# Summing eight squared slices on VectorE in pairs instead of on GpSimd one by one

### What does this kernel compute?

```python
def rms_norm(x, g):
    xf = x.astype(jnp.float32)
    y = xf * lax.rsqrt(jnp.mean(xf * xf, axis=-1, keepdims=True) + EPS)
    return (y * g.astype(jnp.float32)).astype(x.dtype)

h = rms_norm(x, norm_g[l])
z = h @ w_in[l]
aq, ak, av, ag, bq, bkv, bbg, bg, cu, cg, mg = jnp.split(z, split_at, axis=-1)
...
x = x + merged @ w_out[l]
```

### What does the change do?

The step `ssum` goes from GpSimd's list to VectorE's, in three steps: each adds two squared slices to two others in one operation of 1024 columns, in place, and the last one then adds the two that are left (512 columns) into `rall`. `link` is a helper that makes the engine wait for its own last operation. The squares of slices 4 to 7 now go to buffers 2 and 3 in turn, and wait for the addition that frees them.

```diff
--- before.py
+++ after.py
@@ -42,18 +42,18 @@
     mtr 1
 """
 DVE_ORDER = """
-    split sw 0, x 0, x 1, split sw 1, x 2, split sw 2, x 3, x 4, split sw 3, split sw 4, split sw 5, x 5, x 6, consts, split sw 6,
-    osum, x 7, split sw 7, sums, qs bq, ks sw 0, rdiag, split cmp 0, qn bq, ks sw 1, gates, kn sw 0, ks sw 2, ks sw 3, qtd bq,
-    split cmp 1, kn sw 1, ktd sw 0, kn sw 3, split cmp 2, kn sw 2, ktd sw 1, split cmp 3, split ak 0, ktd sw 2, qs aq, ktd sw 3,
-    split ak 1, qn aq, cmpd 0, cmpd 1, mx 4, ps 4, qtd aq, mx 5, gate ag, split ak 2, ps 5, mx 6, split ak 3, split ak 4, xb 0, ps 6,
-    gate bg, split ak 5, mx 7, ps 7, drain pv0, mx 8, split ak 6, mx 9, gate cg, ps 8, split ak 7, mx 10, ps 9, ps 10, ks ak 0, mx 11,
-    ks ak 1, ps 11, ks ak 2, kn ak 0, ktd ak 0, kn ak 1, kn ak 2, ks ak 3, ktd ak 1, kn ak 3, ktd ak 2, drain ph, ktd ak 3, mx 0, phi2,
-    mx 1, drain pv1, kctr, ps 0, csc, cps, ps 1, ptd 0, ptd 1, mx 2, ps 2, drain pv2, mx 3, ps 3, ptd 2, ptd 3, drain cw, oas, merge 2,
-    oan, merge 1, merge0 0, merge0 1, final 0, final 1
+    split sw 0, x 0, x 1, split sw 1, x 2, split sw 2, x 3, x 4, split sw 3, ssum 0, split sw 4, split sw 5, x 5, ssum 1, x 6,
+    consts, split sw 6, osum, x 7, ssum 2, split sw 7, sums, qs bq, ks sw 0, rdiag, split cmp 0, qn bq, ks sw 1, gates, kn sw 0,
+    ks sw 2, ks sw 3, qtd bq, split cmp 1, kn sw 1, ktd sw 0, kn sw 3, split cmp 2, kn sw 2, ktd sw 1, split cmp 3, split ak 0,
+    ktd sw 2, qs aq, ktd sw 3, split ak 1, qn aq, cmpd 0, cmpd 1, mx 4, ps 4, qtd aq, mx 5, gate ag, split ak 2, ps 5, mx 6,
+    split ak 3, split ak 4, xb 0, ps 6, gate bg, split ak 5, mx 7, ps 7, drain pv0, mx 8, split ak 6, mx 9, gate cg, ps 8,
+    split ak 7, mx 10, ps 9, ps 10, ks ak 0, mx 11, ks ak 1, ps 11, ks ak 2, kn ak 0, ktd ak 0, kn ak 1, kn ak 2, ks ak 3, ktd ak 1,
+    kn ak 3, ktd ak 2, drain ph, ktd ak 3, mx 0, phi2, mx 1, drain pv1, kctr, ps 0, csc, cps, ps 1, ptd 0, ptd 1, mx 2, ps 2,
+    drain pv2, mx 3, ps 3, ptd 2, ptd 3, drain cw, oas, merge 2, oan, merge 1, merge0 0, merge0 1, final 0, final 1
 """
 POOL_ORDER = """
-    ssum 0, ssum 1, ssum 2, ssum 3, ownh, ssum 4, ssum 5, sso, ssum 6, ssum 7, osum, sums, qs bq, ks sw 0, ks sw 1, ks sw 2, ks sw 3,
-    qs aq, xb 1, xpad, ks ak 0, ks ak 1, ptc, ks ak 2, ks ak 3, phi2, oas
+    ownh, sso, osum, sums, qs bq, ks sw 0, ks sw 1, ks sw 2, ks sw 3, qs aq, xb 1, xpad, ks ak 0, ks ak 1, ptc, ks ak 2, ks ak 3,
+    phi2, oas
 """
 
 NCONST = 8 + 1 + 32 + 4
@@ -492,14 +492,6 @@
                     pool.wait_ge(c_in, 16)
                     pool.wait_ge(misc_done, 16)
                     pool.tensor_tensor(ho[:, :, :], xoh[:, :, :], bc(gcol, [P, NK, QH]), ALU.mult).then_inc(ho_done, 1)
-                elif kind == "ssum":
-                    pool.wait_ge(sqx_done, a + 1)
-                    if a == 0:
-                        ins = pool.tensor_copy(rall[:, :], sqx[:, 0, :])
-                    else:
-                        pool.wait_ge(ssum_done, a)
-                        ins = pool.tensor_tensor(rall[:, :], rall[:, :], sqx[:, a % 4, :], ALU.add)
-                    ins.then_inc(ssum_done, 1)
                 elif kind == "sso":
                     pool.wait_ge(sqo_done, 1)
                     link(pool.tensor_tensor(sqo[:, 0:4, :], sqo[:, 0:4, :], sqo[:, 4:8, :], ALU.add))
@@ -587,8 +579,8 @@
                 elif kind == "ssq":
                     act.wait_ge(xw_loaded[part(a)], 16)
                     if a >= 4:
-                        act.wait_ge(ssum_done, a - 3)
-                    act.activation(sqx[:, a % 4, :], xw_of(a)[:, 0:SEQ], ACT.Square).then_inc(sqx_done, 1)
+                        act.wait_ge(ssum_done, (a - 4) // 2 + 1)
+                    act.activation(sqx[:, a if a < 4 else 2 + a % 2, :], xw_of(a)[:, 0:SEQ], ACT.Square).then_inc(sqx_done, 1)
                 elif kind == "sso":
                     act.wait_ge(misc_done, 16)
                     act.activation(sqo[:, :, :], xoh[:, :, :], ACT.Square).then_inc(sqo_done, 1)
@@ -776,6 +768,12 @@
                     dve.wait_ge(hi_done, u + 1)
                     raw = xw_of(k)[:, SEQ:2 * SEQ] if a == "sw" else raw_of(a, k)[1]
                     low(kv_lo[:, u % NUNIT, :], raw, kv_hi[:, u % NUNIT, :]).then_inc(lo_done, 1)
+                elif kind == "ssum":
+                    dve.wait_ge(sqx_done, 4 + 2 * a)
+                    link(dve.tensor_tensor(sqx[:, 0:2, :], sqx[:, 0:2, :], sqx[:, 2:4, :], ALU.add))
+                    if a == 2:
+                        link(dve.tensor_tensor(rall[:, :], sqx[:, 0, :], sqx[:, 1, :], ALU.add))
+                    dve.sem_inc(ssum_done, 1)
                 elif kind == "consts":
                     dve.wait_ge(misc_done, 16)
                     dve.wait_ge(c_in, 16)
@@ -1128,7 +1126,7 @@
                     pe.matmul(tr_bank[:, 0:2], sso2[:, :], ones[:, 0:2], start=True, stop=True)
                     pe.matmul(tr_bank[0:QH, 2:4], sso[:, :], ones[:, 0:2], start=True, stop=True).then_inc(tr_made, 1)
                 elif kind == "sums":
-                    pe.wait_ge(ssum_done, NK)
+                    pe.wait_ge(ssum_done, 3)
                     wait_tr_free(pe, step)
                     for t in range(NT):
                         ins = pe.matmul(tr_bank[:, 2 * t:2 * t + 2], rall[:, t * P:(t + 1) * P], ones[:, 0:2], start=True, stop=True)
```

### What did one profiled run look like?

The page is one execution under the profiler, slowest core; times in us unless marked ns, Lnnn a source line. Parts: engine busy times, 40 slices in busy tenths (PEclk is TensorE's granted clock), DMA queues, the critical chain, the costliest instruction groups (busy, mean ns, idle before and its releaser), DMA issues.

```text
span 218.4 us, 3574 instructions; the slowest of 8 cores (214.5 to 218.4 us)
## 1 busy us (share of the span) xinstructions
PE 194.1 (89%) x1126; PEld 128.0 (59%) x1126; DVE 87.8 (40%) x165; ACT 69.5 (32%) x152; POOL 43.6 (20%) x61
## 2 busy tenths in 40 slices
PE   7269999989999999999999589999999999776773
PEld 7147876846767777665754353454546696423451
DVE  0178994377636567622325462154320001214101
ACT  2394640377130437531227622230410016000100
POOL 5142766566004001300004630100000000100000
PEclk9757999999999999999999999999999999969997
DMA  5999999516969962992499952999959990999911
GB/s 112 260 326 323 363 332 338 206 42 210 303 227 251 296 254 96 309 303 90 183 299 291 341 213 63 314 270 323 330 197 284 294 362 30 294 287 312 350 75 48
DMA packets 8401, 53.49 MB, mean 245 GB/s; under 512 B 1088, under 2 KB 1472, under 8 KB 2368
## 3 DMA queue, kind: packets, MB, share of 16 engines
q1 hardware_dynamic: 7808, 52.47, 75.1%
q10 hardware_dynamic: 576, 0.81, 1.3%
HBM read 53.01 MB, written 0.26 MB: 244 GB/s over the span
## 4 chain that ended last, share of the span: by engine, by line
PE 75%; DMA 12%; DVE 5%; issue 4%; ACT 2%; DVEq 0%; SPq 0%; ACTq 0%
PE PS L1094 10%; PE PS L1098 9%; PE PS L1100 9%; PE PS L1099 9%; PE PS L1048 8%; DMA ring<-wst 8%; PE PS L1246 7%; PE PS L1106 4%; PE PS L1062 4%; DMA xw_sb<-xw 4%; PE PS L1088 2%; PE PS L1228 2%; PE PS L1053 2%; PE PS L1260 2%; PE PS L1057 2%
## 5 line engine op out<-in xcount | busy, mean ns | idle before, releaser
L1098 PE MATMUL PS<-kv_hi,hT_hi 128*128 128x512 f32 x64 | 27.3, 427 | 6.4 <-DVE hT_lo L771 6.4
L1099 PE MATMUL PS<-kv_lo,hT_hi 128*128 128x512 f32 x64 | 26.3, 411 | 0.0
L1100 PE MATMUL PS<-kv_hi,hT_lo 128*128 128x512 f32 x64 | 26.2, 410 | 0.0
L486 POOL TENSOR_SCALAR st<-st 128x4 f32<-128x4 f32 (+3 forms) x12 | 4.4, 366 | 105.4 <-DVE st L937 49.6
L1094 PE MATMUL PS<-ring,ho 128*64 128x512 f32 x96 | 23.0, 602 | 0.0
L1048 PE MATMUL PS<-ring,ho 128*64 128x256 f32 x160 | 19.0, 384 | 0.0
L1098 PEld LDWEIGHTS PS<-kv_hi,hT_hi 128*128 128x128 f32 x64 | 12.7, 198 | 9.7 <-issue 7.0
L918 DVE TENSOR_REDUCE st<-PS 128x1 f32<-128x512 f32 x12 | 8.3, 692 | 21.8 <-PE PS L1196 13.2
L689 ACT ACTIVATE Pr<-PS,st 128x512 f32<-128x512 f32 x12 | 8.2, 686 | 26.9 <-DVE st L918 25.1
L487 POOL TENSOR_TENSOR st<-st,half_pow 128x4 f32<-128x4 f32 (+3 forms) x12 | 15.4, 1285 | 1.8
L1048 PEld LDWEIGHTS PS<-ring,ho 128*64 128x64 f32 x160 | 10.8, 136 | 7.0 <-issue 2.4
(11 more groups left out here) (228 smaller groups left out, 300.6 us busy)
## 6 DMA issues: line engine op xcount, KB each, us to landing
ring<-wst SPq DMA_DIRECT2D x45, 1024.0 KB, 12.0
xw_sb<-xw SPq DMA_DIRECT2D x4, 512.0 KB, 9.5
ring<-xw SPq DMA_DIRECT2D x2, 1024.0 KB, 14.7
misc_sb<-misc SPq DMA_DIRECT2D x1, 800.0 KB, 17.3
late_sb<-late ACTq DMA_DIRECT2D x1, 384.0 KB, 7.4
xr_sb<-xr ACTq DMA_DIRECT2D x1, 256.0 KB, 2.7
out<-acc SPq DMA_DIRECT2D x4, 64.0 KB, 2.0
w_sb<-w ACTq DMA_DIRECT2D x1, 128.0 KB, 8.9
```

What stands on the lines that cost most here:

```text
L1098: pe.matmul(o, s[0], m[0], start=start, stop=False)
L1099: pe.matmul(o, s[0], m[1], start=False, stop=False)
L1100: return pe.matmul(o, s[1], m[0], start=False, stop=stop)
```

### What were the times without the change?

| | |
|---|---|
| time, median of 3 runs | 219.55 us (219.02 to 219.74) |
| the profiled execution | 220.63 us, span 218.4 us on the slowest core (core 7) |
| spans of the 8 cores | 214.5 to 218.4 us |
| busy on core 7 | PE 194.1 us (89%), DVE 87.8 (40%), ACT 69.5 (32%), POOL 43.6 (20%) |
| POOL L501, the additions to rall | x7, 10.0 us busy, mean 1426 ns |
| PE L1098, first projection matmul | idle before it 6.4 us, ended by DVE hT_lo L771 |
| PE in 19 to 30 us | busy 11.00 of 11.00 us, clock 1.00 |
| PE in 13 to 19 us | busy 5.96 of 6.00 us, clock 0.51 |
| PE in 46 to 100 us | busy 53.01 of 54.00 us, clock 1.00 |

### Did it help?

The kernel now needs 1.4% more time.

| | before | after |
|---|---|---|
| time, median of 5 runs | 219.59 us (219.02 to 219.91) | 223.54 us (221.96 to 224.18) |
| ratio | | 1.0143, 95% interval 1.0091 to 1.0194 |
| mean over the 8 cores, from the trace: first projection matmul | 12.80 us | 12.19 us |
| TensorE ready for `sums` | 37.29 us | 36.91 us |
| TensorE's wait there | 0 | 2.21 us |

The change makes the kernel 1.43% slower, about 3.1 us by the ratio; the two medians of the table differ by 3.95 us. The mean span of the 8 cores in the trace grew from 217.0 to 219.2 us, by 2.2 us.

What follows compares the result with a forecast made beforehand. TensorE was taken to bound the stage up to `sums`, with later work following in program order. 219.55 + 2.4 us gave 222.0, or 223.6 with the low clock; 223.2 us was predicted, range 221.2 to 224.8.

Steps and rivals of the forecast that it cites:

- the wait: At `sums`, TensorE ready at 37.6 us idles some 2.9 us until about 40.45, 2.4 us later than before.
- the first two wide additions: In VectorE's list before the last pair: these two 1024-column additions fit into slack.
- the last pair: `ssum 2`, behind `osum` and `x 7` on VectorE: does not fit into slack, starts about 37.85, ends about 40.45 us.
- the durations on VectorE: VectorE's additions: 1.20 us estimated for 1024 columns, from 0.43 us for 256 and 0.68 us for 512.
- The total of about 4.7 us: On VectorE: the work that the moved additions add to it, about 4.7 us.
- the gain at the start: First hT_lo operation on VectorE, no longer overlapped by a GpSimd addition: TensorE starts about 0.5 us sooner.
- the low clock: After TensorE's gap at `sums`: granted clock falls, about 1.6 us lost, somewhat better than even odds.
- the likeliest case: Whole kernel: 223.2 us, between 222.0 us without the low clock and 223.6 us with it.
- the rival end: Stall at `sums` absorbed by shrinking later waits or earlier VectorE, leaving only the 0.5 us start gain: 219.0 us; faster 0.06.

Runs made afterwards that it cites:

- the session on another chip: The kernel after the change, run again unchanged against the kernel before: 222.68 us in its one execution with 8 full-clock cores, against a median of 219.85 us.

### Why was the prediction right, and where its terms were off?

The prediction said 223.2 us (221.2 to 224.8), slower; 223.54 us was measured, a ratio of 1.0143 (1.0091 to 1.0194).

**The main cause.** TensorE, which before had no idle time from its first projection matmul to its step `sums`, now waits there: 2.21 us on average, because `sums` needs the last two additions, and VectorE can make them only behind its step `osum`, which itself waits for TensorE. Behind the wait the granted clock fell to half for 3.4 us on 7 of 8 cores, 1.5 us more on each of these. Less 0.4 us of an earlier arrival, that is 3.15 us at the matmul of the diagonal (47.88 against 44.73 us on average over the cores). With only this pair moved ahead of `osum`, and all other parts of the change kept, the wait fell to 0.62 us and the mean span from 218.92 to 215.36 us, below the 216.51 us of the kernel before (mean spans here and below are, unless said otherwise, those of the cores whose mean granted clock was above 0.94).

**Right: which addition matters.** The prediction found slack for the first two wide additions and none for the last pair. After the change TensorE was busy for 14.00 of 14.00 us from 19 to 33 us on every core, and the first two run from about 18.7 and 23.3 us. In the kernel before, with the operations of that pair added in that place and GpSimd left as it was, TensorE waited 2.62 us and the mean span grew by 3.7 us.

**Right: the durations on VectorE.** 1.20 us was estimated for 1024 columns from those of 256 and 512; the trace has 1.22 us for the last one, and 0.69 us for the 512 columns. The second of the three took 2.28 us on 7 of 8 cores, beside an operation of GpSimd's; it lies in slack and cost nothing. The total of about 4.7 us is more than the prediction's own durations give without the links (3 x 1.20 + 0.68 = 4.28 us); it enters no other number.

**Right in kind, too large: the wait.** 2.9 us were forecast, 2.2 came. Two terms were off. Each `link` was put at 0.36 us, taken from tiny operations; behind the wide ones it showed as 0.11 and 0.26 us of gap (1.22 + 0.11 + 0.69 + 0.26 = 2.28 us against 2.60). And VectorE's `osum` started 0.46 us after the start of TensorE's last `osum` matmul, on all 8 cores, where it was 0.87 us before; the forecast had taken the old distance over.

**Right: the gain at the start.** 0.5 us was forecast from the one VectorE operation that overlapped a GpSimd addition (1.29 instead of 0.75 us). The first matmul came 0.61 us sooner on average, 0.54 us of it by that operation, and TensorE was ready for `sums` 0.39 us sooner. With nothing changed but that overlap, in the kernel before, the operation took 0.75 us on all 8 cores. The Trainium skill, page "SBUF — State Buffer", section "Who interferes with whom", says that a VectorE instruction with two SBUF inputs and a GpSimd instruction that reads SBUF exclude each other, and that the one which starts first keeps the port to its end. This case's traces agree: the GpSimd addition ran from 11.08 to 12.34 us, and the VectorE operation that began at 11.60 ended 0.55 us behind it, at 12.89.

**The clock: right, and underrated.** The prediction gave the low clock somewhat better than even odds and 1.6 us, from one gap late in the kernel with 0.67 behind it. It came on 7 of 8 cores in the first trace and on 8 of 8 in the second, at 1.5 us each. That it is caused by the wait was shown by filling the wait with 8 matmuls whose result is thrown away: the wait's end did not move, the clock stayed at full speed on all 8 cores, the stretch from `sums` to the matmul of the diagonal took 7.41 instead of 8.96 us, and the mean span fell by 1.7 us, 218.92 to 217.22. The Trainium skill, page "TensorE: Matmul & The Clock Gate", section "What's actually happening", names two levels of the clock, 1.2 and 2.4 GHz, and recent activity as what chooses between them. The traces agree: the level held behind the filled wait, and the two levels show in the issue of the 128x512 matmuls, every 0.23 us on core 4 and every 0.43 us in core 0's slow stretch. Since the metric is the slowest of 8 cores, one core without the low clock helps nothing.

**How the terms make the time.** Forecast: 2.4 us for the wait less the start, and 1.2 of 1.6 us for the clock in the likeliest case, 3.6 us in all. In the traces at the matmul of the diagonal: 1.8 us and 1.3 us on average over the cores, 3.15 us in all. The wait was sized 0.6 us too large; the clock's share was close.

**Missed: 0.9 us that comes back later.** At the end the mean span of the 8 cores in the traces has grown by 2.2 us (217.0 to 219.2), and by 2.4 us in the session on another chip (216.51 to 218.92). The prediction let the whole delay reach the end. In the kernel before TensorE waits 0.36 us for VectorE at 89 us and 0.26 us at 149 us; after the change both waits are gone on all 8 cores, and behind them 2.28 of the 3.15 us are left. This is not the rival end, in which later waits shrink because TensorE comes late: with the last pair ahead of `osum` TensorE was 0.13 us early at the matmul of the diagonal, and both waits were gone as well. What removed them is not known. They make 0.6 of the 0.9 us; the rest is open.

**Part of the closeness is luck.** The slowest core lost more than the mean: 3.1 us by the ratio, 3.95 us by the two medians, 2.8 us in the session on the other chip (222.68 against 219.85 us). The five executions behind the 223.54 us lie between 221.96 and 224.18 us. The forecast growth of 3.6 us was 0.5 us too large for the matmul of the diagonal and 1.4 us too large for the mean span, and came out close because the slowest core lost more than the mean; why it did is not shown.

### What carries over to other kernels?

When work is moved to an engine with idle time, look not at its busy share but at what stands ahead of the work in that engine's list: here an engine that was busy for 40% of the span delayed the bottleneck by 2.2 us, since a step ahead of the work itself waits for the bottleneck. A wait of TensorE is to be priced with the clock behind it: here 2.2 us of idle time cost 3.7 us up to the matmul of the diagonal. If such work must stay, put it ahead of the step that waits (1.6 us less wait here), and if the wait can't be avoided, matmuls thrown away in it won back 1.7 us.

### What did the runs show of the hardware that was not expected?

- The clock did not fall in the wait but after its end, 0.8 to 2.3 us behind it on the seven cores. On core 0 the wait ended at 39.26 us, the granted clock was 1.00 in 39 to 41 us and 0.57 in 41 to 45 us:

```profile
39.00:41.00 2.00, 1.74 (x12) 1.63 (x13) 1.03 (x3) 0.63 (x1) 0.00 (x0) 1.00 0.25 107
41.00:45.00 4.00, 4.00 (x12) 3.14 (x11) 0.63 (x2) 0.00 (x0) 2.33 (x3) 0.57 0.70 246
45.00:47.00 2.00, 2.00 (x10) 1.59 (x10) 0.05 (x1) 1.32 (x4) 0.00 (x0) 1.00 0.10 41
```

- The same wait need not have the same end: core 4 waited the same 2.20 us as core 0, started `sums` at the same 39.26 us, and kept the full clock. With the pair alone added to the kernel before (wait 2.62 us) one core had the low clock for 6.8 us, the other seven for 3.4 us.
- From the start of TensorE's last `osum` matmul to VectorE's `osum` it is 0.87 to 0.90 us on all cores of the kernel before and of its two variants (the pair alone added, the overlap at the start removed), and 0.46 or 0.47 us on all cores of the kernel after and of the variant with the filled wait, whether VectorE had been idle for 0.2 or for 2 us. It goes with the program and not with the moment: where it is long, VectorE's list up to `osum` is that of the kernel before, and where it is short, additions stand ahead. The small wait at 89 us likewise went in every variant with additions ahead of it in VectorE's list. What sets this was not tried and stays open; at `osum` it made the wait 0.4 us shorter than forecast.
- Where VectorE's second wide addition met GpSimd's multiplication into `ho`, the one that started first kept its time. Core 0 and core 1 after, GpSimd and then VectorE:

```profile
22.97 1.50 POOL L494 TENSOR_TENSOR ho<-misc_sb,cin_sb 128x640 f32<-128x640 f32 x1 [17.73 <-DMA misc_sb<-misc]
23.28 2.28 DVE L773 TENSOR_TENSOR kn<-kn 128x1024 f32<-128x1024 f32 x1
...
23.14 2.33 POOL L494 TENSOR_TENSOR ho<-misc_sb,cin_sb 128x640 f32<-128x640 f32 x1 [17.91 <-DMA misc_sb<-misc]
23.14 1.22 DVE L773 TENSOR_TENSOR kn<-kn 128x1024 f32<-128x1024 f32 x1
```

On seven cores the addition started 0.2 to 0.6 us behind the multiplication and took 2.28 us. On core 1 both started at 23.14 us; there the addition took 1.22 us and the multiplication 2.33 us, where it took 1.43 to 1.81 us on the others. TensorE lost nothing by either.
